# Moving the weight chunks' high-part copies on ScalarE, and the gate chain ahead of the first scores

## What was changed

In the first block's projections and in the second's, ScalarE's calls of `next_hi` move from the middle of a chunk (after its first evacuations) to its start. In the chunks of gq and gk the order of other work changes too: the gate's Abs, Exp and Ln come before the first evacuation of gq and before the first relus; ScalarE's Exp of `ebl` comes right after that evacuation, instead of after gk; and VectorE takes the gate's sums (`L2326`, `L2327`) ahead of `scores(0)` and `scores(4)`. No operation is added or left out.

```diff
@@ -1587,12 +1587,8 @@
             evac(iq[:, 1, :])
             for j in range(2):
                 evac(Bc[:, j, :], ACT.Identity, bias=C1[:, V1["gla_b_gate"] + j:V1["gla_b_gate"] + j + 1])
-            gate_evac = W.g
-            evac(gq[:, 0, :])
-            relus(0)
-            next_hi()
-            W.wait_released(gate_evac - 2)
-            W.wait_released(gate_evac - 1)
+            W.wait_released(W.g - 2)
+            W.wait_released(W.g - 1)
             for j in range(2):
                 L.mark(af((t0, t1)[j][:, :], Bc[:, j, :], ACT.Abs))
             L.wait()
@@ -1601,31 +1597,35 @@
             L.wait()
             for j in range(2):
                 af((t0, t1)[j][:, :], (t0, t1)[j][:, :], ACT.Ln, bias=eps[:, 1:2]).then_inc(gla_act, 1)
+
+
+            next_hi()
+            evac(gq[:, 0, :])
+            act.wait_ge(exp_arg, 1)
+            af(ebl[:, :, :], ebl[:, :, :], ACT.Exp, scale=1.0 / 16).then_inc(gla_act, 1)
+            relus(0)
             evac(gq[:, 1, :])
             relus(4)
 
 
+            next_hi()
             evac(gk[:, 0, :])
             relus(8)
+            evac(gk[:, 1, :])
+
+
             next_hi()
-            evac(gk[:, 1, :])
-            act.wait_ge(exp_arg, 1)
-            af(ebl[:, :, :], ebl[:, :, :], ACT.Exp, scale=1.0 / 16).then_inc(gla_act, 1)
-
-
             for t in range(NTOK):
                 tm_tile(gv, 0, t)
                 gla_exp(0, t)
-                if t == 1:
-                    next_hi()
+            next_hi()
             for t in range(NTOK):
                 tm_tile(gv, 256, t)
                 if t < 3:
                     gla_exp(0, 4 + t)
-                if t == 1:
-                    next_hi()
-
-
+
+
+            next_hi()
             act.wait_ge(relu_used, 12)
             evac(dq[:, 0, :])
             gla_exp(1, 0)
@@ -1633,27 +1633,25 @@
             gla_keys(0)
             gla_exp(1, 2)
             gla_exp(1, 3)
-            next_hi()
             evac(dq[:, 1, :])
             for x in range(4, 7):
                 gla_exp(1, x)
+            next_hi()
             evac(dq[:, 2, :])
-            next_hi()
             evac(dq[:, 3, :])
             gla_keys(1)
 
 
+            next_hi()
             evac(dk[:, 0, :])
             W.skip(3)
-            next_hi()
             evac(dk[:, 1, :])
             W.skip(4)
+            next_hi()
             for t in range(2):
                 evac(dk[:, 2 + t, :])
                 gla_out(2 * t)
                 gla_out(2 * t + 1)
-                if t == 0:
-                    next_hi()
 
 
             act.wait_ge(dist_out, 16)
@@ -1979,9 +1975,8 @@
                     fox_out(n - 4)
 
             for x, c0 in enumerate(KQV):
+                next_hi()
                 for t in range(2 if x % 3 < 2 else 5):
-                    if t == (1 if x % 3 < 2 else 2):
-                        next_hi()
                     s = W.arrive()
                     m = 2 * (x // 3) + t
                     if x % 3 < 2:
@@ -2000,7 +1995,7 @@
                 if x == 0:
                     forget()
             for m in range(12):
-                if m % 2 == 1:
+                if m % 2 == 0:
                     next_hi()
                 if m < 4:
                     s = W.arrive()
@@ -2318,8 +2313,6 @@
             L.mark(v_.memset(Qp[:, :, :], 0.0))
             L(v_.memset(t2[:, :], 1.0))
             L(v_.memset(chunks(t2[:, :])[:, :, 0:1], 0.0))
-            W.skip(1)
-            scores(0)
             for j in range(2):
                 tj = (t0, t1)[j]
                 dve.wait_ge(gla_act, j + 1)
@@ -2327,11 +2320,14 @@
                 L(v_.tensor_tensor_scan(Bc[:, j, :], t2[:, :], tj[:, :], 0.0, ALU.mult, ALU.add))
             for j in range(2):
                 L.mark(v_.tensor_copy(ebl[:, j, :], chunks(Bc[:, j, :])[:, :, CHUNK - 1:CHUNK].rearrange("p c t -> p (c t)")))
-            gq_group = W.g
-            W.skip(1)
-            scores(4)
             L.wait()
             dve.sem_inc(exp_arg, 1)
+
+
+            for x in (0, 4):
+                W.skip(1)
+                scores(x)
+            gq_group = W.g - 5
             W.skip(1)
             scores(8)
             W.skip(1)
```

## The computation

```python
proj = h @ w_in                         # a_u, a_v, g_q, g_k, g_v, g_r, g_a, d_q, d_k, d_v, d_iq, d_ik, d_iw, gates
# GLA: g = log forget gate of g_a; b = cumsum(g) inside chunks of 64
o_inter = einsum('bhtd,bhde->bhte', qc * exp(b), state)
new_state = exp(b_last) * state + einsum('bhsd,bhse->bhde', kc * exp(b_last - b), vc)
# DSA: per block of 128 queries
score = einsum('bths,bth->bts', relu(einsum('bthd,bsd->bths', iqb, ik)), iwb)
_, top_idx = lax.top_k(where(admissible, score, -inf), topk)
p = softmax(q . k[top_idx] * hd**-0.5 + bias)
out = einsum('btkh,btkhd->bthd', p, v[top_idx])
# second block
q, k, v, f_logit, c_b, c_c, c_in, gate_a, gate_c = split_cols(u @ w_in_2)
log_f = log_sigmoid(f_logit + b_forget); F = cumsum(log_f)      # logit = q.k/sqrt(Dh) + F[t] - F[s]
```

## Where the time went without the edit

| | before |
|---|---|
| runs, us | 2272.5, 2270.76, 2273.53 (median 2272.5) |
| profiled execution, us | 2272.5, span 2270.8 |
| busy share of the span | PE 94%, DVE 43%, ACT 31%, POOL 27% |
| mean granted clock of TensorE | 0.947 |
| chain that ended last | PE 88%, DVE 8%, ACT 1%, issue 1%, DMA 1% |

### Profiler output for the unedited kernel

The page is one execution under the profiler, slowest core; times in us unless marked ns, Lnnn a source line. Parts: engine busy times, 40 slices in busy tenths (PEclk is TensorE's granted clock), DMA queues, the critical chain, the costliest instruction groups (busy, mean ns, idle before and its releaser), DMA issues.

```text
span 2270.8 us, 28611 instructions
## 1 busy us (share of the span) xinstructions
PE 2145.1 (94%) x11806; PEld 1781.3 (78%) x11806; DVE 986.3 (43%) x1501; ACT 710.5 (31%) x880; POOL 621.2 (27%) x150
## 2 busy tenths in 40 slices
PE   7999998999979999979999998899999979999997
PEld 6688787888757666669999998788778768888885
DVE  4365486776436656542223226331332243223224
ACT  2442235322234555432111223343232232221222
POOL 0223132334300000023344442221244314444440
PEclk6899999999988999989999998899999979999997
DMA  8021221655216999812222221111123212222320
GB/s 246 32 75 57 86 64 56 204 178 175 93 37 220 335 334 336 294 56 94 93 92 89 80 90 56 56 56 57 56 90 96 75 37 93 93 96 99 100 93 37
DMA packets 176218, 261.30 MB, mean 115 GB/s; under 512 B 13209, under 2 KB 141898, under 8 KB 176126
## 3 DMA queue, kind: packets, MB, share of 16 engines
q1 hardware_dynamic: 174590, 257.91, 34.3%
q10 hardware_dynamic: 1536, 2.10, 0.3%
HBM read 257.88 MB, written 2.11 MB: 114 GB/s over the span
## 4 chain that ended last, share of the span: by engine, by line
PE 88%; DVE 8%; ACT 1%; issue 1%; DMA 1%; SPq 0%; DVEq 0%; ACTq 0%
PE PS L700 65%; PE PS L1228 7%; PE PS L1250 4%; DVE Hf L2077 2%; PE PS L1382 1%; DVE Hf L2058 1%; PE PS L856 1%; PE PS L760 1%; PE PS L1194 1%; PE PS L1270 1%; PE PS L775 1%; DVE R L2089 1%; PE PS L1334 1%; DVE nmax L2302 1%; PE PS L933 0%
## 5 line engine op out<-in xcount | busy, mean ns | idle before, releaser
L662 POOL TENSOR_TENSOR w_lo<-w_raw,w_hi 128x2048 fp32r<-128x2048 f32 x133 | 618.6, 4652 | 1575.4 <-ACT w_hi L1501 1575.4
L700 PE MATMUL PS<-HH,w_hi 128*128 128x512 f32 (+1 forms) x1936 | 602.0, 349 | 28.8 <-DVE HL L2051 27.3
L700 PE MATMUL PS<-HL,w_hi 128*128 128x512 f32 (+1 forms) x1936 | 599.6, 347 | 0.0
L700 PE MATMUL PS<-HH,w_lo 128*128 128x512 f32 (+1 forms) x1936 | 596.8, 346 | 0.0
L1501 ACT ACTIVATE w_hi<-w_raw 128x2048 fp32r<-128x2048 f32 x133 | 254.7, 1915 | 717.8 <-DMA w_raw<-in_w_ffn_in 299.5
L700 PEld LDWEIGHTS PS<-HH,w_hi 128*128 128x128 f32 x1936 | 339.5, 191 | 82.1 <-issue 33.6
L700 PEld LDWEIGHTS PS<-HH,w_lo 128*128 128x128 f32 x1936 | 338.7, 191 | 45.6
L700 PEld LDWEIGHTS PS<-HL,w_hi 128*128 128x128 f32 x1936 | 338.4, 190 | 44.7
L2762 DVE TENSOR_TENSOR actf<-PS,sg 128x528 f32<-128x528 f32 (+1 forms) x44 | 30.8, 700 | 427.3 <-PE PS L700 427.3
L2773 DVE TENSOR_TENSOR yacc<-yacc,PS 128x528 f32<-128x528 f32 (+1 forms) x176 | 122.4, 696 | 105.5 <-PE PS L700 105.4
L2655 DVE TENSOR_TENSOR m_lo<-m_raw,m_hi 128x2048 fp32r<-128x2048 f32 x56 | 128.1, 2292 | 78.7 <-ACT m_hi L1818 78.0
(11 more groups left out here) (418 smaller groups left out, 2627.6 us busy)
## 6 DMA issues: line engine op xcount, KB each, us to landing
w_raw<-in_w_in SPq DMA_DIRECT2D x49, 1024.0 KB, 5.0
w_raw<-in_w_ffn_in SPq DMA_DIRECT2D x44, 1024.0 KB, 4.9
m_raw<-in_w_exp_gate SPq DMA_DIRECT2D x56, 512.0 KB, 4.2
m_raw<-in_w_exp_up SPq DMA_DIRECT2D x56, 512.0 KB, 5.5
m_raw<-in_w_exp_down SPq DMA_DIRECT2D x56, 512.0 KB, 4.8
w_raw<-in_w_ffn_out SPq DMA_DIRECT2D x22, 1024.0 KB, 4.9
mod_late<-in_w_mod SPq DMA_DIRECT2D x16, 1024.0 KB, 5.3
w_raw<-in_w_out SPq DMA_DIRECT2D x8, 1024.0 KB, 4.8
```

The source lines that it names most:

```text
L662: pool.tensor_tensor(w_lo[:, s, :], w_raw[:, s, :], w_hi[:, s, :].bitcast(F32), ALU.subtract).then_inc(split, 1)
L700: ins = mm(o, l, r, **k)
```

## Forecast, written ahead of the run

TensorE was taken to set the pace mostly, VectorE in short stretches. The sum was 2272.5 - 1 (gate) + 5 (ScalarE waits) - 2 (lottery) = 2274.5, rounded up to 2275 us for clock dips; range 2263 to 2286.

## Timing with the edit

The kernel now needs 1.2% more time.

| | before | after |
|---|---|---|
| median of the runs beside each other, us | 2271.63 | 2297.94 |
| ratio (95% interval) | | 1.0124 (1.0101 to 1.0146) |
| profiled execution: span, us | 2270.8 | 2299.1 |
| mean granted clock of TensorE | 0.947 | 0.945 |
| DMA in the chain that ended last | 1% | 3% |

What follows compares the result with a forecast made beforehand.

Steps and rivals of the forecast that it cites:

- an earlier copy takes no wait off the chunk path: Weight chunks: load, copy and subtraction take 11.6 us against two chunks of lead, over 22 us, so no wait is removed.
- the cost of ScalarE standing before the load: Chunk starts: up to 6.9 us on load and copy fills PSUM slots; TensorE waits, partly hidden behind VectorE; +5 us.
- half a microsecond: Sum of 2274.5 us rounded up to 2275 for two clock dips that new waits may bring.
- The 2 us counted for the second block's V2 chunk: Second V2 chunk: TensorE waits 2 us while ScalarE is on load and copy; part of the +5 us.
- the subtractions as a lottery worth -2 us: Moved GpSimd subtractions fall on other VectorE operations: -2 us on the mean, several either way.
- the forecast's way to a faster kernel: Subtractions fall where VectorE has no blocked operation, three holds of 3 to 4 us and the slow clock go: 2262 us.
- the slow clock behind the gate: After the gq wait, 24 matmuls took 8.12 us against about 5.6 elsewhere; would go in the 2262 us case.
- the gate: Abs, Exp, Ln leave the path of TensorE's 2.42 us gq wait; about 4 us other waiting comes: net 0 to -2.

## Afterwards

### Why the prediction was wrong

**The main cause.** The change costs 26 us because copies that had stood in the middle of a chunk now stand at its start. There ScalarE, which takes its program in order, stands before a load that TensorE has only just let go (idle for 4.17 and 3.86 us in the first block's two v chunks), copies for 1.9 us, and evacuates PSUM only then; moving the first block's copies alone made the kernel 14 us slower. The second cause is GpSimd: its 4.6 us subtraction follows each copy, and in its new place holds VectorE operations on the path; moving the second block's copies alone made it 10 us slower, with operations of 4.06, 4.88 and 4.89 us in the chain that last 0.17 or 0.75 us alone. The gate's new order alone changed nothing (ratio 0.9989 to 1.0028). Where GpSimd's long reads were taken out of both kernels, 18 of the 26 us stayed by the medians (13.6 us between the two profiled executions); the traces show the loss in the first block, and the second block lost 0.3 us.

**Right: an earlier copy takes no wait off the chunk path.** It was reckoned that load, copy and subtraction need 11.6 us, against two chunks of lead of over 22. The rows named for that don't show a chunk's length, but the chain bears it out: 24 matmuls took 5.57 us and more, and a chunk has 48 of them or as much in smaller ones. In the changed parts TensorE waited for no subtraction before, and once, for 0.39 us, after; so there was nothing to win.

**Half right: the cost of ScalarE standing before the load.** The mechanism was foreseen: 6.9 us of load and copy, four PSUM slots full, near 3 us of waiting in each v chunk. Measured were 3.9 and 3.1 us there. But the term was set at +5 us in all, half of the waits counted, since a share was to hide behind VectorE, and the first block's copies alone cost 14. Three things were mis-sized. The clock after each wait was granted at 0.66 over 5 us, and one tile took 4.62 us instead of 2.84, 1.8 us more for each v chunk; the forecast gave the clock half a microsecond. The chunks of gk and dk and the second u chunk were not counted, where ScalarE stood before its load in the same way. And little was hidden: with the changed kernel's two v copies alone put back, TensorE was ahead by 6.4 us at the end of the attention, more than the whole +5. The 2 us counted for the second block's V2 chunk did not show: without GpSimd's long reads that block lost 0.3 us.

**Wrong: the subtractions as a lottery worth -2 us.** It was said that a moved subtraction falls on other VectorE operations, with a small gain on the mean, from the held operations around 300 us alone. The place of a subtraction is no chance: it begins as the copy ends, so where the copy's place in the chunk is fixed, so is what it meets. In the first block the gain was there: of four held operations of 2.46 to 4.55 us in the chain from 285 to 400 us one was left, of 4.41 us. So that half of the forecast's way to a faster kernel, that such holds go, came true, and waits for ScalarE came in their place; the other half, the slow clock behind the gate, did not (24 matmuls in 8.03 us, before 8.12). In the second block the kernel before had a subtraction at 1599.16 us while VectorE idled for TensorE; moved half a chunk, it met the convolution's products (5.03 us instead of 0.75) that TensorE was waiting behind. Held operations there went from three to seven, and seven it was again with the second block's copies moved alone, five of them as long to within 0.2 us: no lottery. The forecast never set the moved subtractions beside VectorE's work of the second block, and gave that block 2 us in all, where its copies alone cost 10.

**Right alone, wrong together: the gate.** The new order was to take away TensorE's 2.42 us of waiting for the second gq tile and to bring about 4 us of other waiting, the moved copy included. Alone, without the copy, it does about that: waits of 0.80 and 3.11 us, no change in time, with the second scan of the gate's sums at 1.24 us. With the copy moved as well, the subtraction began at 111.13 us, 0.33 us ahead of that scan, and the scan took 5.41 us; the first relus waited behind it, TensorE waited 2.60 and 5.48 us, and it had lost 5.7 us by the third chunk. With GpSimd's long reads out of both kernels that loss was 3.6 us.

**The range.** 2263 to 2286 us left out 2298, because the two terms were summed as 5 and -2 where moving the one block's copies costs 14 and the other's 10. They are also not independent: the kernel before already paid for held operations in its attention (with the long reads taken out it took 2257.19 us instead of 2271.17), so undoing one of the two lets part of the other into the path.

**The page that bears on it.** The Trainium skill, page "SBUF — State Buffer", section "Who interferes with whom", says that a VectorE instruction with two SBUF inputs contends with a GpSimd instruction that reads SBUF, and not with one that only writes it. The traces agree: products and scans of two SBUF inputs took up to 5.41 us beside subtractions, while MATCH_REPLACE8, with one, took its usual 0.68 us beside a subtraction, and a 128x1 operation of 0.160 us (nmax) lay inside a memset. By that section an operation that comes second waits for the whole of the other, and the 5.03 us from 0.03 us after the start of a 4.51 us subtraction agree. One input did not spare every operation: a TENSOR_SCALAR of 0.49 us alone took 1.80 us at the end of a subtraction, and no run here shows why.

### What to carry to other kernels

Before moving work to an earlier place on an engine that works in order, ask what it will wait for there, and what stands behind it: the 7 us of a load and a copy cost here as soon as TensorE ran out of PSUM slots, and it paid again in its clock (a tile of 4.62 us instead of 2.84 behind each wait). Then follow what the moved work triggers on the next engine, and lay that beside the other engines' timelines in every stretch that the diff touches, not in one. Work that was never waited for has nothing to gain from being earlier.

### What was not expected of the hardware

An operation on 128x1 elements, 0.16 us alone, took up to 4.5 us beside a GpSimd subtraction of 4.6 us, and a VectorE scan 5.41 us instead of 1.22. Taking GpSimd's long reads out of the kernel before made it 0.8% faster (0.5 to 1.0%): 11 to 24 us of its time hung on them, or on the length of GpSimd's work, which this edit shortens too.
